# adaLN modulation: all pieces at the start, or most of them inside phase 1 and attention

## The chip, the cores and the metric

One Trainium2 chip, all eight cores; each core computes one batch element with the same program. The metric is the device time in microseconds of the slowest core.

## The reference

Two layers of a hybrid backbone over 2048 latent and 256 context tokens with 1024 features. What matters here is the modulation: a vector of 6 x 1024 values per layer, once for the latent tokens (from c) and once for the context tokens (from c_ctx), cut into six sections (shift, scale and gate for the mixer; shift, scale and gate for the FFN).

```python
for l in range(DEPTH):                                   # DEPTH = 2
    mod_lat = (silu(c) @ w_ada[l] + b_ada[l])            # (6*1024,)
    mod_ctx = (silu(c_ctx) @ w_ada[l] + b_ada[l])
    sh1, sc1, g1, sh2, sc2, g2 = split(mod_lat, 6)       # the same for ctx
    h_lat = rms_norm(x, norm1_g[l]) * (1 + sc1) + sh1
    h_ctx = rms_norm(ctx, norm1_g[l]) * (1 + csc1) + csh1
    y_lat, y_ctx = hybrid_mixer(h_lat, h_ctx, ...)       # in-projection, attention | Fourier | convolution, out-projection
    x = x + g1 * y_lat
    x = x + g2 * swiglu(rms_norm(x, norm2_g[l]) * (1 + sc2) + sh2, ...)
    # in layer 0 the same for ctx
return rms_norm(x, final_g)
```

Sections 0 and 1 (sh1, sc1) are needed at the first norm of a layer, section 2 at its out-projection, sections 3 to 5 at its FFN; those of layer 1 only after the whole of layer 0.

## The kernel before

The program is one straight list of operations. A helper (lines 45 to 192) records for each what it reads and writes, and puts semaphore waits where two operations on different engines touch the same bytes. Each engine runs its own operations in the order of the list; there is no other scheduling. DMA loads are issued from two queues: POOL's, for all loads that turn f32 into bf16 (weights), and SP's, for the rest. Each DMA belongs to a named slot, and the next DMA of the slot waits for the one before.

SBUF is one arena of byte offsets that the stages use one after the other (the functions are called AV for a view at an offset, PS for one of eight PSUM banks). Nearly all operations carry the line of a small helper: L301 mm (matmul), L304 tr (transpose), L314 act, L317 tt and L328 stt (element by element), L332 and L334 cp (copy), L337 recip, L343 dma.

- Opening (347 to 393): constants; c and c_ctx come in with the last of a row of small SP loads (line 368, slot c1), Silu makes sc_bf (two columns). Then 24 pieces, 12 for each layer: a POOL load of w_ada (1024 x 512, 1 MB in bf16) into one of four buffers at 49152 to 81920, eight matmuls with two output rows, a copy into modrow (two partitions). Then 48 transposes a layer bring modrow to columns (modT), the bias is added, and gm = (1 + scale) * norm gain is made with 32 small DVE operations.
- x (395 to 408): five tiles (four of 512 latent tokens, one of 256 context tokens), each loaded by SP to xtok at 73728, transposed and stored feature by feature to DRAM (xs). xtok overlaps the fourth w_ada buffer.
- Phase 1 (434 to 528), for each layer: POOL loads w_in, 16 DMAs. Then the five tiles: eight chunks of q and k (eight 512-column matmuls each), with a rope tail one chunk behind (a permuting matmul, a DVE product, an addition on POOL, line 476); the norm of the next tile (p1_norm: ACT's Square, eight ones-matmuls, sqrt, reciprocal, eight products and eight activations); SP's load of the tile after that; four chunks of V; two of uf; four for the convolution. The rope tail of the last chunk stands behind the first V chunk.
- Attention (530 to 650), 4 heads: in layer 0 eight query tiles of 256 latent tokens with 18 key blocks each and one context tile with two blocks; a key block is a stage: two score matmuls, ACT's Exp, and, two stages later, four matmuls with V and ones. At a tile's first stage POOL copies the query set of the next tile (att_Q, two copies) into one of two buffers per head parity. Ten stages after a tile's end the head norm (att_fin_b) uses PSUM bank 7.
- Then the Fourier part, convolution, out-projection with the second norm, and the FFN.

Of the kernel before, what the change touches and what calls it, by code (L numbers as in the profile page):

```python
# [6 lines left out]
F32 = mybir.dt.float32  # L7
BF16 = mybir.dt.bfloat16
AF = mybir.ActivationFunctionType
ALU = mybir.AluOpType  # L10
# [189 lines left out]
D = 1024  # L200
KD = D // 128
# [7 lines left out]
VROWS = 132  # L209
R_BADA, R_N1, R_N2, R_CB, R_LG, R_LB, R_CW = 0, 48, 56, 64, 66, 68, 70  # L210
# [13 lines left out]
def build_program(N, NC, DEPTH):  # L224
# [23 lines left out]
    cmatf_d = din("cmatf", [128, 2, 128], F32)  # L248
    out_d = nc.dram_tensor("out", [N, D], F32, kind="ExternalOutput").ap()
    xs_d = nc.dram_tensor("xs", [KD, 128, T], F32).ap()  # L250

    from contextlib import ExitStack
    es = ExitStack()
# [4 lines left out]
    def AV(off, shape, dt, parts=128):  # L258
        esz = mybir.dt.size(dt)
        n = 1  # L260
        for d_ in shape:
            n *= d_
        assert off % 4 == 0 and off + n * esz <= ARENA, (off, shape)
        a = arena[:, off // 4:(off + n * esz + 3) // 4]
        if dt != F32:
            a = a.bitcast(dt)
        a = a[0:parts, 0:n]
        if len(shape) == 2:
            a = a.rearrange("p (a b) -> p a b", b=shape[1])
        elif len(shape) == 3:  # L270
            a = a.rearrange("p (a b c) -> p a b c", b=shape[1], c=shape[2])
        elif len(shape) == 4:
            a = a.rearrange("p (a b c d) -> p a b c d", b=shape[1], c=shape[2], d=shape[3])
        return a

    def PS(bank, dt=F32):
        a = psum[:, bank, :]
        return a if dt == F32 else a.bitcast(dt)
# [21 lines left out]
    def mm(out, lhsT, rhs, start=True, stop=True):  # L300
        P.add("pe", lambda e: e.matmul(out, lhsT=lhsT, rhs=rhs, start=start, stop=stop), [lhsT, rhs], [out])  # L301

    def tr(out, in_, ident):
        P.add("pe", lambda e: e.transpose(out, in_, ident), [in_, ident], [out])  # L304
# [11 lines left out]
    def tt(eng, out, a, b, op):  # L316
        P.add(eng, lambda e: e.tensor_tensor(out=out, in0=a, in1=b, op=op), [a, b], [out])  # L317

    def ts(eng, out, a, s1, op0, s2=None, op1=None):
        rd = [a] + [s for s in (s1, s2) if not isinstance(s, (int, float, type(None)))]  # L320
        if op1 is None:
            P.add(eng, lambda e: e.tensor_scalar(out=out, in0=a, scalar1=s1, scalar2=None, op0=op0), rd, [out])
        else:
            P.add(eng, lambda e: e.tensor_scalar(out=out, in0=a, scalar1=s1, scalar2=s2, op0=op0, op1=op1), rd, [out])
# [5 lines left out]
    def cp(eng, out, in_):  # L330
        if eng == "act":
            P.add("act", lambda e: e.activation(out=out, in_=in_, func=AF.Copy), [in_], [out])  # L332
        else:
            P.add(eng, lambda e: e.tensor_copy(out=out, in_=in_), [in_], [out])  # L334
# [7 lines left out]
    def dma(eng, out, in_, slot, group=None):  # L342
        P.add(eng, lambda e: e.dma_start(out=out, in_=in_), [in_], [out], slot=slot, group=group)  # L343

    cpr = _Rot(["act", "dve"])
# [21 lines left out]
        ts("dve", gcol[:, l:l + 1], gcol[:, l:l + 1], 1.0 - lam_init, ALU.mult)  # L367
    dma("sp", sc_f[:], cc_d.rearrange("(k p) t -> p k t", p=128), "c1")
    act(sc_bf[:], sc_f[:], AF.Silu)
    modrow = AV(0, (DEPTH * 6 * D,), F32, parts=2)  # L370
    wa_bufs = [AV(49152 + i * 8192, (KD, 512), BF16) for i in range(4)]
    war = _Rot(range(4))
    pbr = _Rot(range(1, 8))
    for l in range(DEPTH):
        for pc in range(12):
            bi = war.next()
            wa = wa_bufs[bi]
            dma("pool", wa, w_ada_d[l, :, pc * 512:(pc + 1) * 512].rearrange("(k p) n -> p k n", p=128), "wa%d" % bi)
            pb = PS(pbr.next())
            for k in range(KD):  # L380
                mm(pb[0:2, :], sc_bf[:, k, :], wa[:, k, :], start=(k == 0), stop=(k == KD - 1))
            cp(cpr.next(), modrow[:, l * 6 * D + pc * 512: l * 6 * D + (pc + 1) * 512], pb[0:2, :])
    for l in range(DEPTH):
        pb = PS(pbr.next())
        for r in range(48):
            tr(pb[:, 2 * r:2 * r + 2], modrow[:, l * 6 * D + r * 128: l * 6 * D + (r + 1) * 128], ident_f[0:2, 0:2])
        pv = pb[:, 0:96].rearrange("p (r v) -> p r v", v=2)
        for v in range(2):
            tt("dve", modT[:, l, :, v], pv[:, :, v], vT[:, l * VROWS + R_BADA: l * VROWS + R_BADA + 48], ALU.add)
        for n_i, (sec_sc, rg) in enumerate(((1, R_N1), (4, R_N2))):  # L390
            for k in range(KD):
                ts("dve", gm[:, l, n_i, k, :], modT[:, l, sec_sc * 8 + k, :], 1.0, ALU.add)
                ts("dve", gm[:, l, n_i, k, :], gm[:, l, n_i, k, :], vT[:, l * VROWS + rg + k: l * VROWS + rg + k + 1], ALU.mult)

    XTOK = 73728
    XIN = 90112
# [37 lines left out]
    for l in range(DEPTH):  # L434
# [47 lines left out]
        for ti, (t0, W) in enumerate(all_tiles):  # L482
            is_ctx = t0 >= N
            col = 1 if is_ctx else 0
            hT = hTs[ti % 2]
            pend_rope = None
            for ch in range(8):
                pb = PS(pbr.next())
                for k in range(KD):
                    mm(pb[:, 0:W], w_in[:, k, ch * 128:(ch + 1) * 128], hT[:, k, 0:W], start=(k == 0), stop=(k == KD - 1))  # L490
                dst = (QT if ch < 4 else KT)[:, ch % 4, t0:t0 + W]
                if is_ctx:
                    cp(cpr.next(), dst, pb[:, 0:W])
                else:
                    qraw = qraws.next(); t1 = t1s.next()
                    cp("act", qraw[:, 0:W], pb[:, 0:W])
                    tt("dve", t1[:, 0:W], pb[:, 0:W], ropec[:, t0:t0 + W], ALU.mult)
                    if pend_rope is not None:
                        rope_tail(*pend_rope)
                    pend_rope = (qraw, t1, dst, t0, W)  # L500
            if ti + 1 < nt_:
                p1_norm(ti + 1)
                if ti + 2 < nt_:
                    p1_load(ti + 2)
            for s_ in range(W // 128):
                pb = PS(pbr.next())
                for k in range(KD):
                    mm(pb[:, :], hT[:, k, s_ * 128:(s_ + 1) * 128], w_in[:, k, 1024:1536], start=(k == 0), stop=(k == KD - 1))
                tb = (t0 // 128) + s_
                cp(cpr.next(), V[:, tb, :, 0:128], pb[:, :].rearrange("p (h d) -> p h d", d=128))  # L510
                if s_ == 0 and pend_rope is not None:
                    rope_tail(*pend_rope)
                    pend_rope = None
            for c_ in range(2):
                pb = PS(pbr.next())
                for k in range(KD):
                    mm(pb[:, 0:W], w_in[:, k, 1536 + c_ * 128:1536 + (c_ + 1) * 128], hT[:, k, 0:W], start=(k == 0), stop=(k == KD - 1))
                cp(cpr.next(), ufT[:, c_, t0:t0 + W], pb[:, 0:W])
            for c_ in range(2):
                pa = PS(pbr.next()); pg = PS(pbr.next())  # L520
                for k in range(KD):
                    mm(pa[:, 0:W], w_in[:, k, 1792 + c_ * 128:1792 + (c_ + 1) * 128], hT[:, k, 0:W], start=(k == 0), stop=(k == KD - 1))
                for k in range(KD):
                    mm(pg[:, 0:W], w_in[:, k, 2048 + c_ * 128:2048 + (c_ + 1) * 128], hT[:, k, 0:W], start=(k == 0), stop=(k == KD - 1))
                sg = sigs.next()
                act(sg[:, 0:W], pg[:, 0:W], AF.Sigmoid)
                zdst = zc_[:, c_, 15:15 + W] if is_ctx else zl[:, c_, 15 + t0:15 + t0 + W]
                tt("dve", zdst, pa[:, 0:W], sg[:, 0:W], ALU.mult)

        WOUT_O = 159744  # L530
        w_out = AV(WOUT_O, (KD, D), BF16)
# [101 lines left out]
        for st in stages:  # L633
            h, q0, QW, ki, nk, kb, tn = st
            par = tn % 2
            if ki == 0 and tn + 1 < len(tiles_):
                nh, nq0, nQW, ntn = tiles_[tn + 1]
                att_Q(nh, nq0, nQW, tpar_of[ntn])
            E = att_S(h, q0, QW, kb, tpar_of[tn])
            fifo.append((h, q0, QW, ki, nk, kb, par, E))  # L640
            if len(fifo) > LA:
                do_pv(fifo.pop(0))
            for it in pend:
                it[0] -= 1
            while pend and pend[0][0] <= 0:
                att_fin_b(*pend.pop(0)[1])
        while fifo:
            do_pv(fifo.pop(0))
        while pend:
            att_fin_b(*pend.pop(0)[1])  # L650

        AB = AV(0, (TB, 512), BF16)
        DFB = [(AV(18432 + i * 16384, (NB, 256), BF16), AV(18432 + i * 16384 + 8192, (NB, 256), BF16)) for i in range(2)]
# [337 lines left out]
```

How the kernel before makes its waits and increments, by code:

```python
    def emit(self, engines, sems):  # L171
        need, val, stream = self._need, self._val, self._stream
        for o in self.ops:
            e = engines[o.eng]
            for s, tj in need[o.idx]:
                e.wait_ge(sems[s], val[tj])
            ins = o.fn(e)
            if o.signal:
                ins.then_inc(sems[stream(o)], 16 if o.slot is not None else 1)
# [1 line left out]
    def emit_engine(self, eng_name, e, sems):  # L181
        need, val, stream = self._need, self._val, self._stream
        for o in self.ops:
            if o.eng != eng_name:
                continue
            for s, tj in need[o.idx]:
                e.wait_ge(sems[s], val[tj])
            ins = o.fn(e)
            if DEBUG_LINES:
                NAMES[getattr(ins.ins, "name", None)] = (o.idx, o.dbg)
            if o.signal:
                ins.then_inc(sems[stream(o)], 16 if o.slot is not None else 1)
# [692 lines left out]
    @block.sync  # L885
    def _(e):
        P.emit_engine("sp", e, sems)
        for s in out_slots:
            e.wait_ge(sems[s], P.max_vals[s])
```

## Time and profile before

| | |
|---|---|
| time, median of 2 runs | 3312.86 us (3264.87 to 3360.86) |
| profiled execution | 3298.33 us |
| its span, slowest core (5) | 3296.7 us; the cores lie between 3248.1 and 3296.7 |
| busy | TensorE 84%, DVE 40%, ACT 39%, POOL 8% |
| chain that ended last | TensorE 71%, DMA 10%, DVE 7%, ACT 7%, issue 3% |
| opening and x | 0 to 304 us; phase 1 of layer 0 to 541; attention of layer 0 to about 985 |
| DMA | 185.79 MB, 56 GB/s over the span; the DMA engines are busy in the first three of 40 slices and little after |

The span is the time from the first to the last instruction of the slowest core; the time of the execution is 1.6 us more. A profile shows one execution. PE is TensorE, PEld its weight loads; PEclk is the clock that TensorE was granted, as a share of 2.4 GHz.

### The profile page before, as it was taken

Reading aid. Unit: us, or ns where it says so; the run is one execution under the profiler, and the core shown is the slowest. Engines: PE = TensorE matmul, PEld = TensorE weight load, DVE = VectorE, ACT = ScalarE, POOL = GpSimd, SP = SyncE. Lnnn points to the kernel's source line nnn. Section 1 sums busy time; section 2 is a strip of 40 time slices with the busy share of each in tenths; the row PEclk is TensorE's granted clock in tenths of the full one; section 3 lists DMA queues with packets and bytes.
Section 4 is the critical chain, followed back from the end, with each engine's and each line's share of the span. In section 5 each row is a group of like instructions: output and inputs, shape, how many; then the busy total and the mean of one; then the engine's idle time right before and its main releaser. Section 6 shows DMA issues by size and latency. Waiting matters only on the chain.

```text
span 3296.7 us, 46392 instructions; the slowest of 8 cores (3248.1 to 3296.7 us)
## 1 busy us (share of the span) xinstructions
PE 2765.5 (84%) x16375; PEld 1660.1 (50%) x16375; DVE 1324.6 (40%) x1727; ACT 1274.2 (39%) x2039; POOL 250.6 (8%) x394
## 2 busy tenths in 40 slices
PE   2442899999989867999999388999999678999985
PEld 0131336888877323545444134888876233444433
DVE  0021443344451454444435244344441453444454
ACT  0001345788870533111110244899970432111112
POOL 1100211000001000000001122000010000000000
PEclk8656777899999988999999699999999889999996
DMA  9994111000014043121213411000014142222102
GB/s 141 158 194 153 52 39 27 1 1 2 1 52 154 26 90 77 28 38 21 32 20 66 161 52 39 1 2 2 2 54 152 30 111 39 39 39 39 20 1 102
DMA packets 102239, 185.79 MB, mean 56 GB/s; under 512 B 5120, under 2 KB 60032, under 8 KB 96896
## 3 DMA queue, kind: packets, MB, share of 16 engines
q0 software_dynamic: 63200, 73.67, 15.1%
q1 hardware_dynamic: 38816, 109.17, 9.5%
q8 instruction: 138, 2.26, 0.3%
q14 instruction: 85, 0.70, 0.1%
HBM read 229.22 MB, written 27.26 MB: 78 GB/s over the span
## 4 chain that ended last, share of the span: by engine, by line
PE 71%; DMA 10%; DVE 7%; ACT 7%; issue 3%; POOL 0%; DVEq 0%; SPq 0%; ACTq 0%; POOLq 0%
PE ps L301 70%; ACT arena L314 6%; DMA arena<-w_ada 3%; DVE arena L337 3%; DVE arena L328 3%; DMA arena<-x 2%; DMA arena<-dfts 2%; PE ps L304 1%; DMA xs<-arena 1%; ACT L314 1%; DVE arena L317 1%; DMA arena<-xs 1%; POOL arena L317 0%; DMA s_sc_f<-cc 0%; DMA s_gcol<-subln_g 0%
## 5 line engine op out<-in xcount | busy, mean ns | idle before, releaser
L301 PE MATMUL ps<-arena 128*128 128x256 bf16 (+1 forms) x12958 | 2405.3, 332 | 75.9 <-ACT arena L314 41.6
L301 PEld LDWEIGHTS ps<-arena 128*128 128x128 bf16 x12958 | 1280.5, 100 | 1001.6 <-issue 255.8
L314 ACT ACTIVATE arena<-ps 128x512 bf16<-128x512 f32 (+1 forms) x1378 | 800.8, 593 | 956.1 <-PE ps L301 883.3
L301 PE MATMUL ps<-arena,s_cmat 128*128 128x256 bf16 (+1 forms) x2636 | 563.3, 303 | 182.4 <-ACT arena L314 163.2
L317 DVE TENSOR_TENSOR arena<-ps,arena 128x512 bf16<-128x512 f32 (+2 forms) x286 | 190.8, 668 | 580.1 <-PE ps L301 512.3
L301 PEld LDWEIGHTS ps<-arena,s_cmat 128*128 128x128 bf16 x2636 | 267.8, 102 | 267.6 <-issue 231.2
L328 DVE SCALAR_TENSOR_TENSOR arena<-ps,s_modT,arena 128x512 f32<-128x512 f32 (+1 forms) x504 | 350.1, 719 | 54.4 <-PE ps L301 21.1
L337 DVE RECIPROCAL arena<-ps 128x512 f32<-128x512 f32 x68 | 228.3, 3357 | 331.6 <-PE ps L301 331.6
L332 ACT ACTIVATE arena<-ps 128x512 bf16<-128x512 f32 (+4 forms) x191 | 108.1, 579 | 532.6 <-PE ps L301 372.9
L337 DVE RECIPROCAL arena<-arena 128x512 f32<-128x512 f32 (+1 forms) x41 | 129.5, 3158 | 233.5 <-ACT arena L314 233.5
L304 PE MATMUL ps<-s_cmatf,arena 128*128 128x128 f32 (+1 forms) x371 | 71.7, 354 | 123.5 <-DMA arena<-x 63.6
L314 ACT ACTIVATE arena<-arena 128x256 f32<-128x256 f32 (+3 forms) x109 | 117.2, 1075 | 148.4 <-DVE arena L328 74.8
L301 PE MATMUL ps<-arena,s_sc_bf 128*2 128x512 bf16 x192 | 75.2, 565 | 88.4 <-DMA arena<-w_ada 68.6
L314 ACT ACT_TABLE_LOAD x61 | 78.3, 1283 | 175.9 <-DVE arena L317 74.7
L314 ACT ACTIVATE arena<-arena,s_modT 128x512 bf16<-128x512 f32 (+1 forms) x152 | 100.6, 690 | 97.5 <-DVE arena L328 97.5
L304 PEld LDWEIGHTS ps<-s_cmatf,arena 128*128 128x128 f32 (+1 forms) x371 | 61.8, 211 | 136.1 <-issue 136.1
L334 DVE COPY arena<-ps 128x512 f32<-128x512 f32 (+2 forms) x48 | 32.0, 666 | 242.0 <-PE ps L301 145.1
L343 POOL DMA_DIRECT2D arena<-w_ffn x36 | 30.2, 843 | 1250.2 <-PE ps L301 811.8
L317 POOL TENSOR_TENSOR arena<-arena 128x512 bf16<-128x512 f32 x64 | 80.9, 1265 | 425.9 <-DVE arena L317 425.9
L328 DVE SCALAR_TENSOR_TENSOR arena<-arena,s_gm 128x512 f32<-128x512 f32 (+1 forms) x152 | 101.9, 707 | 18.1 <-ACT arena L314 15.4
L334 DVE CAST arena<-ps 128x512 bf16<-128x512 f32 (+1 forms) x79 | 49.3, 649 | 149.0 <-PE ps L301 148.9
L334 POOL COPY arena<-arena 64x256 bf16<-64x256 bf16 x136 | 49.9, 397 | 742.3 <-PE ps L301 741.9
(49 smaller groups left out, 551.5 us busy)
## 6 DMA issues: line engine op xcount, KB each, us to landing
arena<-xs SPq DMA_DIRECT2D x16, 2048.0 KB, 8.4
arena<-w_ffn POOLq DMA_DIRECT2D x30, 1024.0 KB, 11.8
arena<-w_ada POOLq DMA_DIRECT2D x24, 1024.0 KB, 22.3
arena<-dftc SPq DMA_DIRECT2D x16, 1024.0 KB, 6.1
arena<-dfts SPq DMA_DIRECT2D x16, 1024.0 KB, 8.3
arena<-w_in POOLq DMA_DIRECT2D x32, 288.0 KB, 17.7
xs<-arena SPq DMA_DIRECT2D x1, 9216.0 KB, 29.5
arena<-x SPq DMA_DIRECT2D x4, 2048.0 KB, 17.1
```

The costliest lines, as they stand in the source:

```text
L301: P.add("pe", lambda e: e.matmul(out, lhsT=lhsT, rhs=rhs, start=start, stop=stop), [lhsT, rhs], [out])
L304: P.add("pe", lambda e: e.transpose(out, in_, ident), [in_, ident], [out])
L314: P.add("act", lambda e: e.activation(out=out, in_=in_, func=func, scale=scale, **kw), rd, wr)
L317: P.add(eng, lambda e: e.tensor_tensor(out=out, in0=a, in1=b, op=op), [a, b], [out])
L328: P.add("dve", lambda e: e.scalar_tensor_tensor(out=out, in0=a, scalar=s, in1=b, op0=op0, op1=op1), rd, [out])
L332: P.add("act", lambda e: e.activation(out=out, in_=in_, func=AF.Copy), [in_], [out])
L334: P.add(eng, lambda e: e.tensor_copy(out=out, in_=in_), [in_], [out])
L337: P.add("dve", lambda e: e.reciprocal(out=out, in_=in_), [in_], [out])
L343: P.add(eng, lambda e: e.dma_start(out=out, in_=in_), [in_], [out], slot=slot, group=group)
```

## The change

The number of multiplications stays. The pieces have 256 columns instead of 512, so there are 48. One buffer (wa) takes the place of four. Eight pieces (sections 0 and 1 of layer 0) stay in the opening. The other 16 of layer 0 are called from phase 1 of layer 0, at four places of each tile, until they run out (tiles 0 to 3). The 24 of layer 1 are called in the attention of layer 0, one in each tile that has a fifth key block, on PSUM bank 7. Each piece's two rows go through a small staging buffer (DVE's copy) and SP's store to DRAM (modrow_d); mods_finish reads them back so that one transpose gives all columns, adds the bias and makes gm. It is called for sections 0 and 1 in the opening, for 2 to 5 at the end of phase 1, and for all of layer 1 at the end of attention. The staging buffers lie at 64800 to 70432, free in these stages. In layer 1 the calls in phase 1 find nothing left; they only take a PSUM bank out of the rotation.

```diff
--- before.py
+++ after.py
@@ -248,6 +248,7 @@
     cmatf_d = din("cmatf", [128, 2, 128], F32)
     out_d = nc.dram_tensor("out", [N, D], F32, kind="ExternalOutput").ap()
     xs_d = nc.dram_tensor("xs", [KD, 128, T], F32).ap()
+    modrow_d = nc.dram_tensor("modrow", [DEPTH, 2, 6 * D], F32).ap()
 
     from contextlib import ExitStack
     es = ExitStack()
@@ -367,30 +368,49 @@
         ts("dve", gcol[:, l:l + 1], gcol[:, l:l + 1], 1.0 - lam_init, ALU.mult)
     dma("sp", sc_f[:], cc_d.rearrange("(k p) t -> p k t", p=128), "c1")
     act(sc_bf[:], sc_f[:], AF.Silu)
-    modrow = AV(0, (DEPTH * 6 * D,), F32, parts=2)
-    wa_bufs = [AV(49152 + i * 8192, (KD, 512), BF16) for i in range(4)]
-    war = _Rot(range(4))
+    WA_O = 64800
+    wa = AV(WA_O, (KD, 256), BF16)
+    mstage = AV(WA_O + 4096, (256,), F32, parts=2)
+    mrow = AV(WA_O + 5120, (128,), F32, parts=96)
     pbr = _Rot(range(1, 8))
-    for l in range(DEPTH):
-        for pc in range(12):
-            bi = war.next()
-            wa = wa_bufs[bi]
-            dma("pool", wa, w_ada_d[l, :, pc * 512:(pc + 1) * 512].rearrange("(k p) n -> p k n", p=128), "wa%d" % bi)
-            pb = PS(pbr.next())
-            for k in range(KD):
-                mm(pb[0:2, :], sc_bf[:, k, :], wa[:, k, :], start=(k == 0), stop=(k == KD - 1))
-            cp(cpr.next(), modrow[:, l * 6 * D + pc * 512: l * 6 * D + (pc + 1) * 512], pb[0:2, :])
-    for l in range(DEPTH):
-        pb = PS(pbr.next())
-        for r in range(48):
-            tr(pb[:, 2 * r:2 * r + 2], modrow[:, l * 6 * D + r * 128: l * 6 * D + (r + 1) * 128], ident_f[0:2, 0:2])
-        pv = pb[:, 0:96].rearrange("p (r v) -> p r v", v=2)
+
+    def mods_piece(l, pc, bank):
+        dma("pool", wa, w_ada_d[l, :, pc * 256:(pc + 1) * 256].rearrange("(k p) n -> p k n", p=128), "wa0")
+        pb = PS(bank)
+        for k in range(KD):
+            mm(pb[0:2, 0:256], sc_bf[:, k, :], wa[:, k, :], start=(k == 0), stop=(k == KD - 1))
+        cp("dve", mstage, pb[0:2, 0:256])
+        dma("sp", modrow_d[l, :, pc * 256:(pc + 1) * 256], mstage, "mst")
+
+    def mods_finish(l, s0, s1, bank):
+        r0, r1 = s0 * 8, s1 * 8
+        nr = r1 - r0
         for v in range(2):
-            tt("dve", modT[:, l, :, v], pv[:, :, v], vT[:, l * VROWS + R_BADA: l * VROWS + R_BADA + 48], ALU.add)
+            dma("sp", mrow[v * nr:(v + 1) * nr, :], modrow_d[l, v, r0 * 128:r1 * 128].rearrange("(r p) -> r p", p=128), "mld", group="mf%d_%d" % (l, s0))
+        pb = PS(bank)
+        tr(pb[:, 0:2 * nr], mrow[0:2 * nr, :], ident_f[0:2 * nr, 0:2 * nr])
+        for v in range(2):
+            tt("dve", modT[:, l, r0:r1, v], pb[:, v * nr:(v + 1) * nr], vT[:, l * VROWS + R_BADA + r0: l * VROWS + R_BADA + r1], ALU.add)
         for n_i, (sec_sc, rg) in enumerate(((1, R_N1), (4, R_N2))):
+            if not (s0 <= sec_sc < s1):
+                continue
             for k in range(KD):
                 ts("dve", gm[:, l, n_i, k, :], modT[:, l, sec_sc * 8 + k, :], 1.0, ALU.add)
                 ts("dve", gm[:, l, n_i, k, :], gm[:, l, n_i, k, :], vT[:, l * VROWS + rg + k: l * VROWS + rg + k + 1], ALU.mult)
+
+    bg_pieces = [(0, pc) for pc in range(8, 24)]
+    for l_ in range(1, DEPTH):
+        bg_pieces += [(l_, pc) for pc in range(24)]
+    for pc in range(8):
+        mods_piece(0, pc, pbr.next())
+    mods_finish(0, 0, 2, pbr.next())
+
+    def bg_mods(layer_filter, bank):
+        if bg_pieces and bg_pieces[0][0] == layer_filter:
+            l_, pc = bg_pieces.pop(0)
+            mods_piece(l_, pc, bank)
+            return True
+        return False
 
     XTOK = 73728
     XIN = 90112
@@ -498,6 +518,7 @@
                     if pend_rope is not None:
                         rope_tail(*pend_rope)
                     pend_rope = (qraw, t1, dst, t0, W)
+            bg_mods(l, pbr.next())
             if ti + 1 < nt_:
                 p1_norm(ti + 1)
                 if ti + 2 < nt_:
@@ -511,11 +532,13 @@
                 if s_ == 0 and pend_rope is not None:
                     rope_tail(*pend_rope)
                     pend_rope = None
+            bg_mods(l, pbr.next())
             for c_ in range(2):
                 pb = PS(pbr.next())
                 for k in range(KD):
                     mm(pb[:, 0:W], w_in[:, k, 1536 + c_ * 128:1536 + (c_ + 1) * 128], hT[:, k, 0:W], start=(k == 0), stop=(k == KD - 1))
                 cp(cpr.next(), ufT[:, c_, t0:t0 + W], pb[:, 0:W])
+            bg_mods(l, pbr.next())
             for c_ in range(2):
                 pa = PS(pbr.next()); pg = PS(pbr.next())
                 for k in range(KD):
@@ -526,6 +549,11 @@
                 act(sg[:, 0:W], pg[:, 0:W], AF.Sigmoid)
                 zdst = zc_[:, c_, 15:15 + W] if is_ctx else zl[:, c_, 15 + t0:15 + t0 + W]
                 tt("dve", zdst, pa[:, 0:W], sg[:, 0:W], ALU.mult)
+            bg_mods(l, pbr.next())
+        if l == 0:
+            while bg_mods(0, pbr.next()):
+                pass
+            mods_finish(0, 2, 6, pbr.next())
 
         WOUT_O = 159744
         w_out = AV(WOUT_O, (KD, D), BF16)
@@ -636,6 +664,8 @@
             if ki == 0 and tn + 1 < len(tiles_):
                 nh, nq0, nQW, ntn = tiles_[tn + 1]
                 att_Q(nh, nq0, nQW, tpar_of[ntn])
+            if ki == 4 and not last:
+                bg_mods(l + 1, 7)
             E = att_S(h, q0, QW, kb, tpar_of[tn])
             fifo.append((h, q0, QW, ki, nk, kb, par, E))
             if len(fifo) > LA:
@@ -648,6 +678,11 @@
             do_pv(fifo.pop(0))
         while pend:
             att_fin_b(*pend.pop(0)[1])
+
+        if not last:
+            while bg_mods(l + 1, 7):
+                pass
+            mods_finish(l + 1, 0, 6, 7)
 
         AB = AV(0, (TB, 512), BF16)
         DFB = [(AV(18432 + i * 16384, (NB, 256), BF16), AV(18432 + i * 16384 + 8192, (NB, 256), BF16)) for i in range(2)]
```

## Rows read from the trace of the kernel before

**Rows 1.** Spans of the cores: us, mean granted TensorE clock.

```profile
core 0: 3248.1 us, clock 0.915
...
core 5: 3296.7 us, clock 0.898
```

**Rows 2.** Chain of waits, opening: start us, us, what.

```profile
26.15 12.66 DMA s_sc_f<-cc
...
40.64 9.73 PE ps L301 x32
50.97 24.30 DMA arena<-w_ada
75.40 3.59 PE ps L301 x8
...
159.58 21.99 DMA arena<-w_ada
...
184.54 19.67 DMA arena<-x
...
239.38 14.88 DMA arena<-x
...
303.64 8.48 DMA arena<-xs
```

**Rows 3.** Windows: us, busy (instructions) by engine, PEclk, DMA share, GB/s.

```profile
60.00:80.00 20.00, 9.84 (x24) 2.49 (x24) 1.36 (x2) 1.08 (x2) 3.10 (x4) 0.66 1.14 157
180.00:200.00 20.00, 13.07 (x104) 11.03 (x104) 8.02 (x48) 0.00 (x0) 0.24 (x1) 0.56 1.05 194
```

**Rows 4.** DMA issues: KB each, us to landing (second: issued 3053, third: 3082).

```profile
arena<-w_ffn POOLq DMA_DIRECT2D x6, 512.0 KB, 6.4
...
arena<-w_ffn POOLq DMA_DIRECT2D x1, 512.0 KB, 5.5
...
arena<-w_ffn POOLq DMA_DIRECT2D x1, 512.0 KB, 5.1
...
out<-arena SPq DMA_DIRECT2D x16, 512.0 KB, 2.6
s_cmat<-cmat SPq DMA_DIRECT2D x1, 160.0 KB, 2.9
```

**Rows 5.** Timeline of PE, phase 1: start, us, instruction, [idle before].

```profile
350.43 0.44 PE L301 MATMUL ps<-arena,s_cmat 128*128 128x512 bf16 x1
355.01 3.57 PE L301 MATMUL ps<-arena,s_cmat 128*128 128x512 bf16 x8 [4.14 <-ACT arena L314]
358.37 2.93 PE L301 MATMUL ps<-arena 128*128 128x512 bf16 x8
...
361.39 23.28 PE L301 MATMUL ps<-arena 128*128 128x512 bf16 x88
...
498.15 1.21 PE L301 MATMUL ps<-arena,s_cmat 128*128 128x256 bf16 x8 [2.38 <-ACT arena L314]
```

**Rows 6.** Timeline of POOL, phase 1, tile 0, last two rope additions.

```profile
355.88 1.26 POOL L317 TENSOR_TENSOR arena<-arena 128x512 bf16<-128x512 f32 x1 [1.61 <-DVE arena L317]
370.10 1.27 POOL L317 TENSOR_TENSOR arena<-arena 128x512 bf16<-128x512 f32 x1 [12.96 <-DVE arena L317]
```

**Rows 7.** Timeline of POOL, attention: one tile's two query copies.

```profile
585.53 0.74 POOL L334 COPY arena<-arena 64x256 bf16<-64x256 bf16 x2 [13.67 <-PE ps L301]
```

**Rows 8.** Chain of waits, attention: two tiles in a row.

```profile
710.97 11.42 PE ps L301 x103
...
723.26 11.42 PE ps L301 x103
```

**Rows 9.** Windows: core 0 (560 to 600), core 5 (the same, and phase 1).

```profile
560.00:600.00 40.00, 39.40 (x358) 34.56 (x357) 16.35 (x16) 36.22 (x66) 3.88 (x11) 1.00 0.01 1
...
560.00:600.00 40.00, 40.00 (x306) 32.73 (x304) 15.45 (x15) 31.59 (x56) 1.60 (x5) 0.81 0.01 2
...
360.00:380.00 20.00, 20.00 (x77) 8.27 (x76) 11.67 (x14) 8.90 (x13) 1.27 (x1) 0.81 0.29 106
```

## The prediction

> **What bounds the kernel now.** I read the spans of the cores first: the time is that of core 5, 3296.7 us, while core 0 takes 3248.1 [rows 1]. The profiled execution is 3298.33 us, 1.6 us more than its span; all sums below are made against 3298. It lies 14.5 us under the median of 3312.86, inside the spread of the two runs shown. About 2% (66 us) is what a measurement of this kernel can tell from no change.
>
> Then the chain of waits, for the opening [rows 2]. The first modulation matmul starts at 40.64, because the small load of c lands only at 38.8, and from 50.97 to 181.6 the chain is one w_ada load after another, five of 22 to 24 us each (the first and the last are shown): the DMA engines are full (share 1.14 [rows 3]). Only then, at 184.54, does the load of x start, since its buffer overlaps the fourth weight buffer. The first phase-1 tile is read at 303.64. Phase 1 (to 541) and attention (to about 985) are bound by TensorE: its stretches in the chain follow each other with small gaps. So the opening really has some 110 us to give, and every microsecond for which TensorE stands still in phase 1 or attention counts in full. The question is what the moved pieces wait for there, so I next read the timelines of TensorE and of POOL's queue in both phases.
>
> **The opening.** Before: 24 pieces of 512 columns. After: 8 pieces of 256 on one buffer, so each load starts when the matmuls of the piece ahead are done. A load of just this form (8 x 128 rows of 256 columns, f32 to bf16) is the w1 load of the last FFN group: 5.5 us from issue to landing where it starts alone; over all six loads of 512 KB the median is 6.4, where two overlap [rows 4]. The eight matmuls took 3.59 us for 512 columns at the low clock [rows 2], so 1.8 for 256. With 0.3 for hand-overs a piece is 5.5 + 1.8 + 0.3 = 7.6 us. It can begin once c is there. The load of c took 12.66 us beside four flying w_ada loads [rows 2], and SP's other small loads ahead of it were as slow; a small load took 2.9 us at the very start [rows 4]. With a single w_ada load in flight I estimate 20 us for c and its Silu (bounds: 17, and 40.6 as now). The last piece ends at 20 + 1.8 + 7 x 7.6 = 75; then a copy (0.5), the store of the row (2.6, by the output store [rows 4]) and SP's issues (0.8): x starts at 79 instead of 184.5, a gain of 105. The w_in loads are now queued about 10 us ahead of x and not behind w_ada; the first x load took 19.67, the third 14.88 [rows 2], so perhaps 6 us more. The 96 transposes that go away ran under the x load and give nothing. Sum: **-111** (bounds -75, with c as late as now and a slower load, to -120).
>
> **Phase 1, layer 0: 16 pieces, four in each of tiles 0 to 3.** Each issues a POOL load and an SP store and puts eight matmuls into TensorE's stream right behind the load. POOL runs its queue in order, and the load stands behind rope additions. Tile 0, with the times of before:
> - First piece: TensorE ends chunk 7 at 350.87 [rows 5]; POOL begins the addition of chunk 6 at 355.88 and ends at 357.14 [rows 6]. Load issued 357.2, landed 362.7, matmuls (low clock) to 364.4. The ones-matmuls of the next norm, which ran from 355.01, start 9.4 late; the wait for ACT's Square (4.14) is hidden in this one.
> - Second piece, behind V: its load stands behind the addition of chunk 7, which POOL ended at 371.37 [rows 6], 12.8 us after the ones-matmuls ended (sqrt, reciprocal, eight products, all of the next norm). V takes 9.3 us (2.93, then 24 of the 88 in 23.28 [rows 5]). So POOL is free 3.5 us after V, plus 5.5 for the load, plus about 1 because the 2 MB load of xs starts at the same moment: TensorE waits 10, then 1.8.
> - Third, behind the two uf chunks: the load is issued when the second piece's matmuls end, 5.5 against 4.9 of work (0.7 of it lower clock): 0.7 wait, 1.2 matmuls, 0.7 clock. Fourth: its load fits under the four convolution chunks (8.5 us): 1.0.
> Sum 9.4 + 11.8 + 2.6 + 1.0 = 25 us a tile. Tile 3, whose next norm is only 256 wide, comes to the same with its own times. SP's stores wait for nothing that is late: the one ahead of the next xs load is done before the norm that this load waits for. Four tiles: **+100** (bounds 79, a landing of 5.1 [rows 4] and the full clock, to 120, where the load of xs slows the second piece by 4 us and the third and fourth wait 2 us more).
>
> **Attention, layer 0: 24 pieces, at the fifth key block of the first 24 latent tiles.** POOL's queue again sets the time of issue. The copies of the next query set stand ahead of the load, and they wait until TensorE has read that buffer for the last time, at the end of the tile before: in the trace POOL idles 13.7 us for this in each tile [rows 7]. So the load goes out 0.8 us after the last score of the old tile, and TensorE reaches the piece after 0.45 + 4 stages = 3.2 us, with 12.29 us for 18 stages at the full clock [rows 8]. It waits 0.8 + 5.5 + 0.1 - 3.2 = 3.2 to 3.3 us. Its eight matmuls take 0.9 at the full clock (103 in 11.42 [rows 8]). Queued behind: every score of the tile; ACT, which has exponentials for two stages at most, runs dry. Does the clock fall? After 4.14 us of waiting the next eight 512-column matmuls took 3.57 us (the 1.2 GHz level) and the eight after 2.93, where eight of the stretch behind take 2.12; after 2.38 us of waiting 256 columns took 0.13 at once, so it did not fall [rows 5]. A fall costs 1.45 + 0.81 = 2.3; with 3.3 in between I charge half, 1.1. A piece is 3.3 + 0.9 + 1.1 = 5.3. At the first tile of heads 1 and 2 the copies wait for nothing, and the load is early: 0.9 alone. The bank that the piece shares with the head norm is copied out by DVE before that norm comes, six blocks later: nothing. Sum 22 x 5.3 + 2 x 0.9 = **+118** (bounds: landing 5.1, no fall, 22 x 3.8 + 2 = 86; landing 6.4, a fall each time, 22 x 7.4 + 2 = 165).
> The Trainium skill ("TensorE: Matmul & The Clock Gate", HAM oscillation) says that a burst of matmuls behind each DMA wait starts at the low clock every time. By that rule, at a landing of 5.5, the term is 22 x 6.5 + 2 = 145 and the total 27 us higher; the rows have a wait on either side of this one, so I keep half here, and the fall each time stands in the second rival.
> The Trainium skill ("DMA: Bandwidth & Descriptors", Anatomy of one DMA) gives 2.0 us + bytes / 436 GB/s, an estimate of 4.4 us for 1 MB read. By that the three terms fall by about 40 us in all; the row of 5.5 is the same load on this chip with all cores running, so it decides.
>
> **Small parts.** The second halves end with a DRAM read, one transpose and some additions. For layer 0 they lie under the context tile. For layer 1, 34 small DVE instructions (8.02 us for 48 [rows 3], so 5.7) stand ahead of copies that the Fourier stage needs: **+5**. The bank rotation skips one bank per call: nothing, seven banks stand behind a copy of 0.7 us.
>
> **Sum.** 3298 - 111 + 100 + 118 + 5 = **3410 us**, slower by 3.4%.
>
> **Rivals.**
> - *Slower, by less.* Core 5 ran at a granted 0.81 where core 0 had 1.00 [rows 9]; that is most of the 48.6 us between their spans [rows 1]. If the new waits lighten TensorE's load so that this goes, the slowest core loses that handicap: 3410 - 48 = 3362, just within 2%. For it: core 5 was busy without a gap there, and more waits mean less load. Against: after the 4.14 us wait of phase 1 the 0.81 was back at once [rows 9].
> - *Loads are slower than alone.* All eight cores load in the same moment and the x or dft traffic lies beside: at 6.4 a load and the clock falling every time, attention is +165, phase 1 +115, the opening -104, DVE +5: 3479.
> - *The waits are hidden: faster.* If POOL issues each load more than 5.5 us ahead of its matmuls, only those count: phase 1 16 x 1.1, attention 24 x 0.9, DVE 5: 3298 - 111 + 18 + 22 + 5 = 3232, faster by 2.0%. The point is POOL's place in time: it decides if POOL stands free at the issue. The rows against it are POOL's idle times before the copies and additions, ended by TensorE and DVE [rows 6, 7].
> - *The opening doesn't shrink as said.* If c is as late as now because the small loads are slow by themselves, 3410 + 21 = 3431.
>
> **How the numbers follow.** Forecast 0.58 (its own range 3365 to 3455), lighter clock 0.14, slower loads 0.14, late c 0.07, hidden waits 0.07. The forecast's low end touches the 2% bound (3364) and gives 0.06 to "within". The lighter clock, at that bound itself, gives 0.08 to "within" and 0.06 to slower. Slower: 0.52 + 0.14 + 0.07 + 0.06 = 0.79. Same: 0.06 + 0.08 + 0.01 of the hidden = 0.15. Faster 0.06. The range 3325 to 3490 leaves out the hidden waits and the ends of the rest.
>
> **What would show it.** In the trace of after: first x load issued at 75 to 85 and the pieces ahead 7 to 8 us apart; in phase 1 two long waits of TensorE for w_ada in each of tiles 0 to 3 (about 12 and 10 us) and a short one; in attention about 22 waits of 3 us for w_ada, with POOL's load issue right behind its copies; tiles of 17 instead of 12.3 us; granted clock below 1 in the slices of attention. I am wrong if w_ada lands before TensorE asks for it, or if the copies come earlier than they do now.

## The result and the profile after

The changed kernel is slower: 1.056 times the time of before (95% interval 1.052 to 1.060). The forecast was 3410 us against 3298, a ratio of 1.034; the direction was right, the size was not. Executions in which the cores of one die show a lower clock and a longer time (about half of either kernel's) are left out here and below, or, where a kernel has no other (the 9th key block, below), read on the other die. Before lies at 3259 to 3270 us then (its profiled execution, with 3298, stands above that) and after at 3442 to 3466.

The spans of the cores first (us, mean granted TensorE clock). They lie within 16 us of each other; a core that stands 48 us above another, as in before [rows 1], is not among them.

```profile
core 1: 3440.5 us, clock 0.907
...
core 7: 3425.0 us, clock 0.912
```

**The opening**, in the chain of waits (start us, us, what), beside [rows 2]: loads of w_ada, one after the other, 8.1 us from issue to issue; then the store of the last row; x at 88.67 and the first phase-1 tile at 197.37.

```profile
22.22 1.88 PE ps L302 x8
24.64 5.58 DMA arena<-w_ada
...
32.77 5.59 DMA arena<-w_ada
...
82.22 5.56 DMA modrow<-arena
88.67 19.20 DMA arena<-x
...
116.05 12.66 DMA arena<-x
...
197.37 7.96 DMA arena<-xs
```

**Phase 1 of layer 0**, timeline of PE and then of POOL (start, us, instruction, [idle before and what ended it]), tile 0, beside [rows 5, 6]: the pieces are the lines with s_sc_bf. The first two wait 15.0 and 14.5 us, and each time POOL has issued the load directly behind a rope addition.

```profile
256.85 1.87 PE L302 MATMUL ps<-arena,s_sc_bf 128*2 128x256 bf16 x8 [14.99 <-DMA arena<-w_ada]
...
283.19 1.86 PE L302 MATMUL ps<-arena,s_sc_bf 128*2 128x256 bf16 x8 [14.49 <-DMA arena<-w_ada]
...
291.95 1.03 PE L302 MATMUL ps<-arena,s_sc_bf 128*2 128x256 bf16 x8 [1.83 <-DMA arena<-w_ada]
...
300.83 1.03 PE L302 MATMUL ps<-arena,s_sc_bf 128*2 128x256 bf16 x8 [0.83 <-ACT arena L315]
```

```profile
249.69 1.26 POOL L318 TENSOR_TENSOR arena<-arena 128x512 bf16<-128x512 f32 x1 [1.54 <-DVE arena L318]
250.89 0.94 POOL L344 DMA_DIRECT2D arena<-w_ada  x1
273.24 1.25 POOL L318 TENSOR_TENSOR arena<-arena 128x512 bf16<-128x512 f32 x1 [21.41 <-DVE arena L318]
274.45 0.91 POOL L344 DMA_DIRECT2D arena<-w_ada  x1
```

**Attention of layer 0**, timeline of PE around one piece, beside [rows 8]: it waits 3.51 us, its matmuls take 1.86 us, where the third and fourth piece of phase 1 took 1.03 at the full clock, and the four-matmul groups behind it 1.03 to 1.06 us where they took 0.60 before the wait. The slow stretch lasts from 562.3 to about 568. A slow stretch of this kind stands behind 19 of the 22 waits; behind the three others, of 3.4 to 3.6 us, the matmuls run at full speed.

```profile
557.98 0.60 PE L302 MATMUL ps<-arena 128*128 128x256 bf16 x4
558.41 0.38 PE L302 MATMUL ps<-arena,s_cmat 128*128 128x256 bf16 x2
562.30 1.86 PE L302 MATMUL ps<-arena,s_sc_bf 128*2 128x256 bf16 x8 [3.51 <-DMA arena<-w_ada]
564.10 1.03 PE L302 MATMUL ps<-arena 128*128 128x256 bf16 x4
...
566.63 1.06 PE L302 MATMUL ps<-arena 128*128 128x256 bf16 x4
...
568.60 0.60 PE L302 MATMUL ps<-arena 128*128 128x256 bf16 x4
```

POOL in the same stretch, beside [rows 7]: the load directly behind the copies.

```profile
555.76 0.74 POOL L335 COPY arena<-arena 64x256 bf16<-64x256 bf16 x2 [16.32 <-PE ps L302]
556.46 0.88 POOL L344 DMA_DIRECT2D arena<-w_ada  x1
```

Where the time went, stage by stage, from the starts of the first xs load, of the first query copies, and of DVE's first copy of the Fourier stage; all us, each column one core at a granted clock of 1.0 in the dense stretches (before: core 0; core 3 has 308.0, 216.8, 426.0, 2308.1):

| stage | before, core 0 | after, core 1 | difference | forecast |
|---|---|---|---|---|
| opening, to the first xs load | 296.3 | 197.4 | -99 | -111 |
| phase 1, layer 0 | 215.0 | 339.8 | +125 | +100 |
| attention, layer 0 | 426.0 | 585.5 | +160 | +118 +5 |
| rest | 2310.8 | 2317.8 | +7 | 0 |

### The profile page after: what moved, and what is told of

Its sections match the earlier page's. It is cut to its first block, busy times and chain, and to the rows that moved or that the text cites. A ratio compares the mean times of both kernels' runs of the same rounds, so it can differ in the third digit from the quotient of the medians.

```text
span 3440.5 us, 46894 instructions; the slowest of 8 cores (3425.0 to 3440.5 us)
## 1 busy us (share of the span) xinstructions
PE 2745.3 (80%) x16474; PEld 1664.3 (48%) x16474; DVE 1336.9 (39%) x1765; ACT 1265.2 (37%) x2027; POOL 270.5 (8%) x418
## 4 chain that ended last, share of the span: by engine, by line
PE 66%; DMA 13%; DVE 8%; ACT 7%; issue 4%; POOL 1%; DVEq 0%; SPq 0%; ACTq 0%; POOLq 0%
PE ps L302 65%; DMA arena<-w_ada 7%; ACT arena L315 6%; DVE arena L338 3%; DVE arena L329 3%; DMA arena<-x 2%; DMA arena<-dfts 2%; PE ps L305 1%; DMA xs<-arena 1%; ACT L315 1%; DVE arena L318 1%; POOL arena L318 1%; DMA arena<-xs 0%; ACT arena L333 0%; DMA out<-arena 0%
## 5 line engine op out<-in xcount | busy, mean ns | idle before, releaser
L333 ACT ACTIVATE arena<-ps 128x512 bf16<-128x512 f32 (+3 forms) x179 | 101.4, 577 | 500.3 <-PE ps L302 287.9
L302 PE MATMUL ps<-arena,s_sc_bf 128*2 128x256 bf16 x384 | 80.0, 380 | 253.8 <-DMA arena<-w_ada 246.6
L302 PEld LDWEIGHTS ps<-arena,s_sc_bf 128*2 128x2 bf16 x384 | 39.0, 108 | 291.8 <-issue 271.4
L305 PE MATMUL ps<-s_cmatf,arena 128*128 128x128 f32 x278 | 63.4, 398 | 125.2 <-DMA arena<-x 55.3
L335 DVE COPY arena<-ps 2x256 f32<-2x256 f32 (+2 forms) x84 | 43.6, 519 | 279.2 <-PE ps L302 182.6
L305 PEld LDWEIGHTS ps<-s_cmatf,arena 128*128 128x128 f32 x278 | 53.1, 211 | 138.0 <-issue 138.0
L329 DVE SCALAR_TENSOR_TENSOR arena<-arena,s_gcol 128x256 bf16<-128x256 f32 x68 | 33.0, 485 | 221.8 <-ACT arena L315 221.8
```

Source lines behind the costliest of these rows:

```text
L329: P.add("dve", lambda e: e.scalar_tensor_tensor(out=out, in0=a, scalar=s, in1=b, op0=op0, op1=op1), rd, [out])
```

## The experiments

The theory: TensorE loses the time waiting for w_ada loads that POOL issues too late, since they stand in its queue behind additions and copies that wait for the same tile's work. Rivals: the pieces cost by what they are (matmuls, copies, traffic); the single buffer costs it wherever the load stands; the new waits merely change the clock.

**The piece later in its tile.**

```diff
-            if ki == 4 and not last:
+            if ki == 13 and not last:
```

> Only edit to the changed kernel: in attention a piece stands at the 14th key block of its tile instead of the 5th, so POOL's load, issued at the tile's start, has some 6 us more. Theory A (the attention term is TensorE's wait for w_ada, 3.5 us in each of 22 tiles, with the slow clock behind it, some 2.9): both go, only the matmuls stay; tiles with a piece fall from 18.4 to 19.7 us to about 13.2, and the time from 3442 to about 3300. Rival B (the pieces cost by what they do there, matmuls with two output rows, DVE's copy, DMA traffic, the shared PSUM bank): tiles stay at 17 us or more and the time above 3400.

Measured 3345 us in one execution (cores at 3306 to 3344; six of them at 3306 to 3313). Attention of layer 0 takes 451.5 us on core 0. The waits of TensorE in that stretch (what it waited for, us in total, times, longest), after and then this kernel:

```profile
PE ps L302 <- DMA arena<-w_ada: 81.8, 22, 5.2
PE ps L302 <- DVE arena L318: 18.4, 5, 4.8
```

```profile
PE ps L302 <- DVE arena L318: 18.4, 5, 4.8
PE ps L302 <- ACT arena L315: 4.5, 11, 1.7
```

The w_ada line is gone, and with it 134 of the 160 us. The remaining 25.5 us over before's 426.0 are the 24 sets of matmuls (about 1 us each) and the additions behind the last one; TensorE is busy for 422 us here and was for 397 in before (core 0; windows of both below). Theory A holds for attention, rival B falls, and the new waits do more than change the clock: they are 81.8 us by themselves.

**What the clock does after shorter waits: 7th and 9th block.**

```diff
-            if ki == 4 and not last:
+            if ki == 6 and not last:        # the other kernel: ki == 8
```

> Only edit: a piece stands at the 7th key block, so TensorE comes 1.4 us later and should wait about 2.1 us instead of 3.5. This measures what the clock does after a wait of that length. If a shorter wait leaves the clock up (as after 2.38 us in the kernel before): a tile costs 12.3 + 2.1 + 0.9 = 15.3 us, granted clock 1.0, time about 3350. If every wait brings it down: 12.3 + 2.1 + 0.9 + 2.9 = 18.2 us a tile, time about 3415.

> Only edit to the changed kernel: a piece at the 9th key block, where TensorE should wait about 0.6 to 0.8 us. If the clock stays up after a wait as short as this, a tile costs 12.3 + 0.8 + 0.9 = 14.0 us and layer 0's attention about 470 us, time about 3330. If it still falls (some 1.8 us as behind the 2.2 us waits at the 7th block), about 505 us and 3365.

Measured 3403 us with the 7th block, in one execution, near the 3415 of a fall behind every wait. With the 9th, cores 4 to 7 end at 3339 to 3351, between the two cases. Attention of layer 0, waits for w_ada in it, how many of them have slow matmuls behind them (the piece's eight over 1.2 us, or a group of four over 0.7), and what is left over the 451.5 us of the 14th block:

| place of the piece | attention, us | waits for w_ada | slow behind | left | left per wait |
|---|---|---|---|---|---|
| 5th block (after, core 1) | 585.5 | 81.8 in 22 | 19 | 52.2 | 2.4 |
| 7th (core 1) | 544.4 | 49.4 in 21 | 19 | 43.5 | 2.1 |
| 9th (core 4) | 485.1 | 20.6 in 21 | 1 | 13.0 | 0.6 |
| 14th (core 0) | 451.5 | none | | 0 | |

Not all that is left is the clock: some 4 us in each of the first three rows are short waits for ACT (8.7 to 8.9 us in 32 or 33 times, against 4.5 in 11 at the 14th block).

The windows of these stretches (us from the start, length, busy and instructions of PE, PEld, DVE, ACT, POOL, granted clock, DMA share, GB/s), 5th, 7th, 9th and 14th block in this order and then before (core 0), show the rest: with a piece in 24 tiles nearly the same 3751 matmuls keep TensorE busy for 470, 461, 431 and 422 us, at a granted clock of 0.89, 0.92, 0.97 and 0.98.

```profile
537.00:1122.00 585.00, 470.03 (x3751) 378.32 (x3751) 214.23 (x254) 370.33 (x662) 54.12 (x110) 0.89 0.20 30
```

```profile
535.00:1079.00 544.00, 461.45 (x3751) 375.29 (x3751) 214.24 (x256) 370.27 (x662) 54.18 (x110) 0.92 0.21 32
```

```profile
538.00:1023.00 485.00, 430.84 (x3752) 361.43 (x3751) 214.52 (x254) 371.29 (x663) 54.72 (x111) 0.97 0.24 36
```

```profile
536.00:987.00 451.00, 422.34 (x3751) 361.00 (x3751) 214.22 (x254) 372.78 (x662) 54.09 (x110) 0.98 0.25 39
```

```profile
511.00:937.00 426.00, 396.90 (x3548) 345.09 (x3549) 195.47 (x181) 366.79 (x659) 26.80 (x74) 0.99 0.03 11
```

So the clock falls behind most waits of 3.7 us and of 2.4 us (the means) alike, and TensorE's busy time grows by 48 and 39 us over the 14th block, 2.2 and 1.9 a wait. Against the kernel with two buffers (below), which has its pieces at the 5th block without a wait and is busy for 429 us, the first figure is 1.8. Behind waits of 1.0 us the clock stays: the one of 21 that has a slow stretch behind it lasted 2.23 us. One piece of the 7th-block kernel on the timeline of PE shows that the fall need not come at once: the piece's own eight matmuls still run at the full clock (1.03), the groups behind it at half (1.06), until 613.6.

```profile
608.59 1.03 PE L302 MATMUL ps<-arena,s_sc_bf 128*2 128x256 bf16 x8 [2.21 <-DMA arena<-w_ada]
609.55 0.75 PE L302 MATMUL ps<-arena 128*128 128x256 bf16 x4
...
610.52 1.06 PE L302 MATMUL ps<-arena 128*128 128x256 bf16 x4
...
613.85 0.60 PE L302 MATMUL ps<-arena 128*128 128x256 bf16 x4
```

**The load's place in POOL's queue, on the same single buffer.**

```diff
+    mods_load(0)
...
     def mods_piece(l, pc, bank):
-        dma("pool", wa, w_ada_d[l, :, pc * 256:(pc + 1) * 256]..., "wa0")
         pb = PS(bank)
         for k in range(KD):
             mm(...)
+        mods_load(l * 24 + pc + 1)      # the load of the next piece
```

> One edit to the changed kernel: the load of the next piece is put into POOL's queue right behind the matmuls of a piece, on the same single buffer; before, it stood in front of its own piece's matmuls, behind the rope additions and copies. This tells the place in the queue from the missing second buffer. Theory A (place): in phase 1 only the third piece of a tile still waits, some 2 us, since the two uf chunks are shorter than a load; phase 1 of layer 0 comes to about 240 us (340 in the changed kernel, 232 with two buffers), attention to about 462, the opening stays (8.1 us a piece, first xs load at about 200), and the time is about 3220. Rival D (one buffer is the loss wherever the load stands, because a load can only start when the last matmul has read the buffer): phase 1 stays above 300 us, attention above 520 and the time above 3350.

Measured 3261 and 3284 us, beside 3268 to 3294 of before on that chip: the net loss is gone, with one buffer. On core 1, attention of layer 0 takes 464.2 us (585.5 in the changed kernel), without a wait for w_ada, and phase 1 261.8 (339.8). What they still cost over before (38 and 47 us, to core 0) the shorter opening gives back (203.7 for 296.3). Rival D falls. Phase 1 is 20 us above what was expected; the third piece of a tile waits up to 7.8 us, since its load is again behind the addition of chunk 7 (timelines of PE and of POOL, tile 0):

```profile
277.19 1.87 PE L302 MATMUL ps<-arena,s_sc_bf 128*2 128x256 bf16 x8 [7.49 <-DMA arena<-w_ada]
```

```profile
267.13 1.26 POOL L318 TENSOR_TENSOR arena<-arena 128x512 bf16<-128x512 f32 x1 [8.71 <-DVE arena L318]
268.35 0.91 POOL L344 DMA_DIRECT2D arena<-w_ada  x1
```

**Two buffers and the load two pieces ahead.**

```diff
-    wa = AV(WA_O, (KD, 256), BF16)
+    was = [AV(WA_O + i * 4096, (KD, 256), BF16) for i in range(2)]
...
+        mods_load(i + 2)                # behind the matmuls of piece i
```

> Two w_ada buffers, and the load of piece i+2 is issued right behind the matmuls of piece i, so a load is under way for one whole call before it is asked for; the pieces stand where the changed kernel has them (5th key block). The two staging tiles move to other SBUF bytes to make room. Theory A (all of the loss is TensorE waiting for loads that POOL issues too late): phase 1 of layer 0 falls from 340 us to about 232, attention from 586 to about 445, the opening by some 25 us as two loads overlap; time about 3170, faster than the kernel before by 3%. Rival C (the load at the head of POOL's queue holds up the rope additions and the copies behind it): phase 1 stays above 260 us and the time above 3200.

Measured 0.982 times before (0.978 to 0.986). Phase 1 of layer 0 takes 231.5 us on core 1, as theory A said and below the 260 of rival C: 15 to 17 above before, which the matmuls of 16 pieces fill. The time is 3207 and not 3170: x starts 25 us earlier (63.7), but the first xs load only 15 us earlier (182.7); attention takes 464 and not 445; and phase 1 of layer 1 had lost 8 us by then unnoticed (below). In attention no wait for w_ada is left at all, yet 464 is 12 more than with the piece at the 14th block: 4 of it are the short waits for ACT (8.9 us against 4.5) and 7 are longer matmuls (429 us busy, below, against 422). On core 0 of this kernel attention takes 460. Why the place matters without a wait wasn't settled.

```profile
414.00:878.00 464.00, 429.39 (x3751) 360.61 (x3751) 212.43 (x256) 370.52 (x662) 54.78 (x109) 0.97 0.23 36
```

**All 48 pieces in the opening, on one buffer.**

```diff
-    bg_pieces = [(0, pc) for pc in range(8, 24)]
...
+    bg_pieces = []
+    for l_ in range(DEPTH):
+        for pc in range(24):
+            mods_piece(l_, pc, pbr.next())
```

> The changed kernel with all 48 pieces in the opening, on the one buffer; nothing stands in phase 1 or attention any more. It prices the buffer apart from the move. If one buffer alone is the loss (8.1 us a piece, the load not overlapped with anything), the opening grows by 40 x 8.1 = 326 us, phase 1 and attention return to 215 and 426 us, and the time is about 3480, near the changed kernel's 3442: the move itself then hid only some 40 us of 326. If the move is the loss and the buffer costs little, the opening is near the 180 us of before and the time about 3270.

Measured 3515 us, 72 more than the changed kernel. The first xs load comes at 542.4 (core 0), 345 later than in the changed kernel (expected 326); attention of layer 0 is back at 427 us, phase 1 at 223. So with one buffer and no load ahead a piece costs 8.1 us in the opening (below, its chain of waits: load, matmuls, load), some 7.8 in phase 1 (125 / 16) and 6.7 in attention (160 / 24): moving 40 pieces out of the opening hides 72 of 345 us, a fifth. Before, with four loads in flight, the 24 pieces of 512 columns ran from 40.6 to 184.5 us [rows 2]: 3.0 us for 256 columns.

```profile
60.50 5.55 DMA arena<-w_ada
66.18 1.88 PE ps L302 x8
68.65 5.63 DMA arena<-w_ada
```

**The skipped PSUM bank.** "Rest" is 7 us longer in the table above. It lies in phase 1 of layer 1 (216.5 and 213.2 us before on cores 0 and 3, 224.0 after on cores 1 and 2), where a call finds no piece but still draws a bank.

```diff
-            mods_piece(l_, pc, bank)
+            mods_piece(l_, pc, pbr.next() if bank is None else bank)    # the bank is drawn only when a piece is left
...
-            bg_mods(l, pbr.next())
+            bg_mods(l, None)
```

> The kernel with the pieces at the 14th key block, with one edit more: a call that finds no piece left takes no PSUM bank out of the rotation. Nothing of layer 0 changes. If the 8 us that phase 1 of layer 1 lost (216 to 224 us) came from the skipped bank (the first uf chunk waits for ACT's copy of V, 2.5 us in place of 1.0 in each tile), phase 1 of layer 1 is back at 213 to 217 us. If it came from something else, it stays at 224.

Measured 215.8 and 212.3 us (cores 0 and 1), 3305 us in one execution: the bank was it. The waits of TensorE for ACT's copy of V in phase 1 of layer 1, after and then this kernel:

```profile
PE ps L302 <- ACT arena L333: 11.6, 4, 4.2
```

```profile
PE ps L302 <- ACT arena L333: 5.6, 3, 2.0
```

**x ahead of the opening's pieces**, on top of the two buffers:

```diff
+        for pc in {0: (0, 1), 512: (2, 3), 1024: (4, 5), 1536: (6, 7)}.get(t0, ()):
+            mods_piece(0, pc, pbr.next())   # behind each of the first four x tiles
```

> As the kernel with loads ahead, and the five x tiles are moved in front of the opening's pieces, two pieces behind each of the first four tiles, since x needs no modulation. If the opening is a chain of waits and not a DMA limit, the first phase-1 tile is read at 125 to 145 us instead of about 170, and the time is about 3130. If the DMA engines are the limit there (w_in, w_ada and x together), it stays above 160 and the time within 1% of the kernel with loads ahead.

Measured 0.985 times before (0.979 to 0.990), no different from the kernel with two buffers. x starts at 21, the first xs load still at 175 to 187. In its chain of waits the next x load stands on SP behind the store of a piece's 2 KB row, which takes 8.4 to 9.8 us:

```profile
39.71 9.80 DMA modrow<-s_mstage
...
50.67 15.20 DMA arena<-x
...
73.91 8.95 DMA modrow<-s_mstage
...
84.03 13.36 DMA arena<-x
```

**All of it together**: two buffers, 14th block, no skipped bank, two buffers for x, one store for the opening's rows.

```diff
+    x_load(0)
     for xi, (t0, W) in enumerate(all_tiles):
+        if xi + 1 < len(all_tiles):
+            x_load(xi + 1)
...
+        if i < 8:
+            cp("dve", mwide[:, pc * 256:(pc + 1) * 256], pb[0:2, 0:256])
+            if i == 7:
+                dma("sp", modrow_d[0, :, 0:2048], mwide, "mst")
```

> Loads ahead on two buffers, pieces at the 14th key block, no bank skipped, and an opening in which x has two buffers and comes before the pieces, whose eight rows go to DRAM in one store. Attention 452 us as with the 14th block alone, phase 1 of layer 0 at 232, of layer 1 at 215. If the opening was held by SP's chain (x loads behind the stores of the pieces' rows), its end comes down from 180 to 120-130 us and the time is about 3120 to 3130; if the DMA engines set it, it stays near 170 and the time is 3175.

Measured 3170 to 3175 us, 0.971 times before (0.969 to 0.973): the best version here, and near the 3175 expected if the DMA engines set the opening. Attention 453.1 us and phase 1 of layer 1 216.3 came as expected. The opening didn't: the first xs load comes 33 us earlier than with two buffers alone (149.3 against 182.7 on core 1), and phase 1 takes 258.4 in place of 231.5, so phase 1 ends 7 us earlier. From 40 to 160 us the DMA engines are nearly full (share 0.96 to 1.13; two of the windows below), the first xs load takes 22.81 us where it took 7.96 in the changed kernel, and the chain of waits of phase 1 has w_ada loads of 15 us. So what was taken out of SP's chain seems to be given back to the DMA engines' limit; no run separates the two.

```profile
60.00:80.00 20.00, 1.86 (x8) 0.87 (x8) 0.41 (x1) 0.00 (x0) 0.87 (x1) 0.50 1.13 231
...
100.00:120.00 20.00, 4.90 (x22) 2.98 (x23) 0.83 (x2) 0.39 (x1) 1.44 (x2) 0.54 1.10 201
```

## Why the prediction was right and wrong

- **Direction and mechanism: right.** Where POOL issues the loads, behind the last rope additions and behind the copies, is what the trace shows, and the runs with the load moved and with the piece moved take the loss away. The number of waits in attention (22) came as said. The rivals of hidden waits and of a late c fell; of the rival of slower loads the falling clock came, the 6.4 us a load did not (5.7 in the median).
- **The opening: nearly right**, -99 to -106 (to core 0 and core 5 of before) for -111. c came in time (first matmul at 22.2; forecast 20), a piece takes 8.1 (7.6), the store of its row 5.56 where the output store's 2.6 was put in. The later x loads took 12.3 to 12.7, less than assumed.
- **Phase 1: under-sized**, 100 for 125. The times came from core 5 at a granted 0.81. At the full clock TensorE reaches a piece earlier while POOL's additions keep their distance of 2.8 to 2.9 us: on core 0 of before chunk 7 ends at 340.6 and the addition of chunk 6 at 349.5, 8.8 us apart instead of 6.3 (the first two lines below). The load beside the xs load took 8.5 us, 3.0 more than alone, not 1 (the third, from the chain of waits of after). The waits for w_ada come to 120.4 us in 12 (forecast some 90).

```profile
340.24 0.38 PE L301 MATMUL ps<-arena,s_cmat 128*128 128x512 bf16 x1
348.19 1.26 POOL L317 TENSOR_TENSOR arena<-arena 128x512 bf16<-128x512 f32 x1 [1.60 <-DVE arena L317]
274.45 8.50 DMA arena<-w_ada
```

- **Attention: the step that failed**, 123 for 160, and in it the clock. Of the 160, 82 are waits for w_ada (forecast 73: 3.3 us each, they took 3.7), 48 longer matmuls behind them (busy 470 us against 422 at the 14th block; forecast 24), 25 the pieces' own matmuls and the end of the stage (422 against 397; forecast 27), and 4 short waits for ACT (forecast none). Only half a fall of 2.3 us was charged to each wait, since after 2.38 us in phase 1 the clock had stayed [rows 5]. That row is of core 5, at a granted 0.81: its eight 512-column matmuls take 2.27 us before this wait and behind it (the last line below). On core 0 of the same trace the same wait, 2.42 us, brings the clock down about 1 us after the matmuls have resumed: the next eight take 3.44 us, where eight took 1.89 before. On cores 1, 2, 3 and 7 it does so too, on core 6 it doesn't. So the bound "no fall" came from a core that was already slowed; the full-speed cores of before would have shown it to be wrong.

```profile
468.21 1.89 PE L301 MATMUL ps<-arena 128*128 128x512 bf16 x8
...
474.68 1.21 PE L301 MATMUL ps<-arena,s_cmat 128*128 128x256 bf16 x8 [2.42 <-ACT arena L314]
475.68 3.44 PE L301 MATMUL ps<-arena 128*128 128x512 bf16 x8
```

```profile
499.19 2.27 PE L301 MATMUL ps<-arena 128*128 128x512 bf16 x8
```

- **The two rules beside the sum.** The Trainium skill ("TensorE: Matmul & The Clock Gate", HAM oscillation) tells of a loop in which a DMA wait ahead of each burst leaves it slow every time; here 19 of the 22 bursts were, and the term worked out by it, 145, was the nearer one. At the 9th block, with waits of 1.0 us, 1 of 21 was. The Trainium skill ("DMA: Bandwidth & Descriptors", Anatomy of one DMA) has a fixed and a variable cost, by which 4.4 us was the estimate for a load; the 48 loads took 5.5 us at least and 5.7 in the median, so the row of the FFN load was the right choice.
- **The skipped bank: wrong**, charged at nothing; it costs some 8 us. What hides behind "seven banks" had to be read at the place where the rotation is tight: the first uf chunk already waited 1.0 us for ACT's copy of V in before.
- **The base: wrong, and it hid part of the miss.** The sum was made against 3298 us, with core 5's lower clock in it, and the same lower clock in the durations; core 0 of the same trace took 3248.1 us [rows 1], other executions about 3265, and from there the change costs 177 us. The terms add up to 112 us; from core 0 of before to core 1 of after it is 192. That 3410 still came within 32 us of 3442 is luck: a base 50 us too high against terms 81 us too low. "Slower, by less" named this handicap, but as something that the change would take away; other executions of before are without it.

## What to carry to other kernels

A load that is written next to its consumer is not prefetched by another engine's queue: it is issued when that queue's own earlier work allows, and that may depend on the very engine that waits. Put the load of the next piece behind the consumer of this one, and check which instruction stands in front of it; here that one line took the time from 1.056 times before back to about 1.00, with no more memory. Price a stall at its wait plus the slow stretch behind it (here some 2 us behind waits of 2 to 4 us), and take the base, the durations and what the clock does from a core whose granted clock is not lowered.

## What the runs showed of the hardware that was not expected

- In attention the clock came down behind 19 of 22 waits of 3.7 us and 19 of 21 of 2.4 us, in the case shown 1 to 1.5 us after the matmuls had resumed, and cost some 2 us each. The length of the wait alone didn't decide: waits of 3.4 to 3.6 us left it up three times, and behind the same 2.42 us in phase 1 of before it fell on five cores and stayed on core 6. What makes the difference wasn't tried.
- A store of a 2 KB row from two partitions took 5.6 us in after (82 to 88 us, DMA share 0.99) and 8.4 to 9.8 us with x ahead of the pieces (share 0.98 in 39 to 50 us, 1.00 in 73 to 83), where 512 KB output stores took 2.6 [rows 4].
